# A two-layer hybrid trunk with mixture-of-experts: router logits taken from the residual stream, selection moved ahead of the gate weights

## The chip, the core and the metric

One Trainium2 chip, of which one core runs the whole program. The metric is device time of one execution in microseconds (us), from the first to the last instruction with what lies around them; lower is better.

## The reference

256 tokens (128 prompt tokens, 128 sample tokens, 1024 features) go through two layers. Each layer has a mixer (layer 0: a state-space scan beside windowed attention; layer 1: gated linear attention) and a hierarchical mixture of experts. Everything is float32. The part that matters here:

```python
def modulate(x, norm_w, shift, scale):          # shift, scale: from an adaLN product, per request group
    return rms_norm(x, norm_w) * (1 + scale) + shift

def hier_moe(h, w_rg, b_rg, w_re, b_re, w_gate, w_up, w_down):
    g_logit = t @ w_rg + b_rg                    # 4 groups
    g_sel   = argmax(g_logit);  g_prob = softmax(g_logit)[g_sel]
    e_logit = (t @ w_re + b_re)[group g_sel]     # 4 experts of that group
    top_v, top_i = top_k(softmax(e_logit), 2);   top_v /= sum(top_v)
    combine = one_hot(g_sel) x local(top_v) x g_prob           # (token, 16 experts)
    act = silu(t @ w_gate[e]) * (t @ w_up[e]) * combine        # 1024 -> 512
    return sum over e of act @ w_down[e]                       # 512 -> 1024

x = x + gate2 * hier_moe(modulate(x, norm_ffn_w, shift2, scale2), ...)
```

## The kernel before, in words

The program is written engine by engine (TensorE, VectorE, ScalarE, GpSimd and the queue of SyncE that issues the weight loads), and semaphores, written `S("name")`, order the engines. Each engine works through its list strictly in order. `xT` holds the residual stream with features on partitions (8 tiles `k` of 128 x 256 tokens), `hT` the normalised input of a sub-layer, `ps` the eight PSUM banks. `mm` is a float32 matrix product, which the trace shows as two MATMUL records (line L302); `turn` is a 128x128 transpose (L461, one record).

**The adaLN products.** `ada(i)`, i up to 39, multiplies one 1 MiB slice of `w_ada` by the condition vector. They depend on nothing but their weights and fill gaps of TensorE. Eight make a unit; `ada_turn` and `ada_mods` turn a finished unit into shifts and scales (`mods`). Unit 5 (i = 32 to 39) is needed only at the end of layer 0's experts.

**Norm and router before.** At the end of a mixer, `add_out` or `residual` writes `xT` tile by tile (semaphore `x_ready`). ScalarE squares each tile, TensorE sums the squares (`sums(k)` in layer 0, `norm(3)` in layer 1), ScalarE takes the root (L1115), VectorE the reciprocal of all 128x256 values (L1429), then 16 products (L1439) with 16 additions on ScalarE (L1122) make `hT`. Only then `narrow` multiplies `hT` by the router's weights `wr`; a copy and a `fold` product give the logits with tokens on partitions, and VectorE goes through the selection in `moe(l)`: some 35 operations of 8 to 40 elements (`step` makes each wait for the one before). They compute the softmax values and the combine weights along with the choice (`SEL`). From `SEL` TensorE makes each token's rank in its expert, VectorE builds the dispatch masks `DISP` and the weighted ones `DISW` (64 slots per expert, all 16 experts: four operations of 128x1024), and TensorE `gather`s the tokens of the first pair of experts. Beside that it transposes `hT` to tokens on partitions (`xtok`), and `DISW` to `CT`, which `scatter` uses. It also writes zeros into banks 4 to 7, where `scatter` accumulates.

**The experts.** Eight pairs of experts per layer: `gate_or_up` twice, `gather` of the next pair, `scatter` of the pair before, `down`. The twelve 1 MiB weight tiles of a pair have twelve homes; a tile of the next pair is loaded when TensorE has used its predecessor (`slot_used`; SyncE, L373). The first twelve tiles of a layer are loaded ahead (`first_load`, L347); in layer 0 six of them take over the ring slots that `ada(34)` to `ada(39)` free.

Of the kernel before, what the change touches and what calls it, by code (L numbers as in the profile page):

```python
# [23 lines left out]
P = 128  # L24
# [38 lines left out]
def constants():  # L63
# [33 lines left out]
(LG, GMAX, OHG, GEX, EPR, EL, EMX, OH1, P2, M2, OH2, DEN, GPR, LOC, CMB, VAL, VMX, SEL, RK, CNT) = \  # L97
    (0, 40, 48, 56, 64, 96, 104, 120, 128, 136, 144, 152, 156, 160, 192, 224, 232, 256, 288, 320)


def build(nc, A, O):
    with ExitStack() as ctx:
# [76 lines left out]
        HT = W(5)[:, 0:FE].rearrange("p (f c) -> p f c", f=FT)  # L179

# [103 lines left out]

        def ada_bank(unit):

            return 3 if unit == 5 else 7
# [165 lines left out]


        @block.tensor
        def _(pe):
# [24 lines left out]
            def ada(i):  # L481

                n, k = a_pos(i), i % KT
                if k == 0 and i >= 0:
                    pe.wait_ge(S("mods"), i // KT + 1)
                wait_landed(pe, n)
                for j in range(4):
                    last = mm(pe, ps[32 * j:32 * j + 32, ada_bank((i + KT) // KT), :], csilu[:, k, :], homes[home[n]][:, j * 512:(j + 1) * 512], k == 0, k == KT - 1)
                used(last)

            def ada_turn(unit):

                pe.wait_ge(S("ada_copied"), unit + 1)
                for c in range(4):
                    last = mm(pe, ps[:, ada_bank(unit), 8 * c:8 * c + 8], asum[:, c * P:(c + 1) * P], pick, True, True)
                last.then_inc(S("ada_turned"), 1)
# [7 lines left out]
            def wait_h(i, k):  # L504

                pe.wait_ge(S("h_ready"), (i * KT + k + 1) * NS)
# [35 lines left out]
            def even():  # L542
# [258 lines left out]
                def sums(k):  # L801
                    pe.wait_ge(S("sq"), KT + k + 1)
                    return mm(pe, ps[:, 0, 0:T], C(MEAN_D), hT[:, k, :], k == 0, k == KT - 1)
# [11 lines left out]
                sums(4)  # L815
                sums(5)
                sums(6)
                sums(7).then_inc(S("ss"), 1)
                for i in range(32, 36):
                    ada(i)  # L820
# [79 lines left out]
            def moe(l):  # L900
                narrow(2 * l + 1, wr[:, l])
                if l == 0:
                    ada(36)
                pe.wait_ge(S("parts_copied"), 2 * l + 2)
                for s in range(NS):
                    last = mm(pe, ps[:, 0, T + 32 * s:T + 32 * s + 32], PARTIAL[:, tk(s)], fold[:, :], True, True)
                last.then_inc(S("logits"), 1)

                if l == 0:
                    for i in range(37, 40):  # L910
                        ada(i)
                pe.wait_ge(S("set_up"), SET_UP)
                for b in range(8):
                    mm(pe, ps[:, 4 + b // 2, (b % 2) * T:(b % 2 + 1) * T], C(IDENT), zero, b % 2 == 0, True, shared=True)
                if l == 0:
                    ada_turn(5)
# [3 lines left out]
                mm(pe, ps[:, 1, 0:16], C(LT), sel[0], True, True)  # L920
                mm(pe, ps[:, 1, 16:32], C(ONES), sel[0], True, False)
                mm(pe, ps[:, 1, 16:32], C(LT), sel[1], False, True)
                mm(pe, ps[:, 1, 32:48], C(ONES), sel[0], True, False)
                mm(pe, ps[:, 1, 32:48], C(ONES), sel[1], False, True).then_inc(S("rank_raw"), 1)

                for g in range(4):
                    if g == 1:
                        pe.wait_ge(S("rank_read"), l + 1)
                    if g == 3:
                        pe.wait_ge(S("mods"), 6)  # L930
                    for k in range(4):
                        last = turn(ps[:, g, k * P:(k + 1) * P], hT[:, (g % 2) * 4 + k, tk(g // 2)])
                    last.then_inc(S("htok_raw"), 1)
# [39 lines left out]
                def scatter(i):  # L973

                    for m in range(KT):
                        last = mm(pe, ps[:, 4 + m // 2, (m % 2) * T:(m % 2 + 1) * T], YS[:, m * P:(m + 1) * P],
                                  CT[:, bass.ds(i, 1), :], False, False, shared=True)
                    last.then_inc(S("scattered"), 1)

                def pair(i, first=False, final=False):  # L980
# [7 lines left out]
                    if first:  # L988
                        pe.wait_ge(S("ct"), 4 * l + 1)
# [13 lines left out]
                    last.then_inc(S("ht_raw"), 1)  # L1003
                    if not first:
                        scatter(i - 1)
# [4 lines left out]

                pe.wait_ge(S("disp"), l + 1)
                pe.wait_ge(S("htok"), 4 * l + 4)
                gather(0)

                for q in range(4):
                    if q == 2:
                        pe.wait_ge(S("hg"), l * PAIRS * 2 + 2)
                    for i in range(4 * q, 4 * q + 4):
                        last = turn(ps[:, (q + 2) % 4, (i % 4) * P:(i % 4 + 1) * P], DISW[:, (i % 2) * D + (i // 2) * P:(i % 2) * D + (i // 2 + 1) * P])
                    last.then_inc(S("ct_raw"), 1)  # L1020
                pair(0, first=True)
                with pe.Fori(1, PAIRS - 1) as i:
                    pair(i)
# [52 lines left out]
            norm(3)  # L1076
# [10 lines left out]
        def _(act):  # L1087
# [19 lines left out]
            def norm(i):  # L1107
                if i == 3:
                    act.wait_ge(S("gla_stored"), 32)
                for k in range(KT):  # L1110
# [3 lines left out]
                act.wait_ge(S("ss"), i + 1)  # L1114
                act.activation(rstd[:, 0, :], ps[:, 0, 0:T], ACT.Sqrt, bias=eps[:, :]).then_inc(S("rms"), 1)  # L1115
                if i < 4:

                    l, c = i // 2, 24 * (i % 2)
                    for k in range(KT):
                        act.wait_ge(S("h_scaled"), i * KT + k + 1)  # L1120
                        for s in range(NS):
                            act.activation(hT[:, k, tk(s)], hT[:, k, tk(s)], ACT.Identity, bias=mods[:, l, c + k, s:s + 1]).then_inc(S("h_ready"), 1)  # L1122
# [182 lines left out]
            def moe(l):  # L1305
                act.wait_ge(S("g_sub"), l + 1)
                act.activation(tiny[:, GEX:GEX + 8], tiny[:, GEX:GEX + 8], ACT.Exp).then_inc(S("g_exp"), 1)
                act.wait_ge(S("e_sub"), l + 1)
                act.activation(tiny[:, EL:EL + 8], tiny[:, EL:EL + 8], ACT.Exp).then_inc(S("e_exp"), 1)
                if l == 0:  # L1310
                    ada_copy(5)
                for g in range(4):
                    act.wait_ge(S("htok_raw"), 4 * l + g + 1)
                    by_row = xtok[:, g // 2, :].rearrange("t (k b p) -> t b p k", k=KT, b=KT)[:, 4 * (g % 2):4 * (g % 2) + 4]
                    act.activation(by_row, ps[:, g, :].rearrange("t (b p k) -> t b p k", b=4, k=KT), ACT.Copy).then_inc(S("htok"), 1)
# [11 lines left out]
                def pair(i, first=False, final=False):  # L1327
# [3 lines left out]

                    act.wait_ge(S("slot_used"), i * (2 * PER_EXPERT) + (base + 4))
                    act.activation(SIL, ps[:, 2, :], ACT.Silu).then_inc(S("sil"), 1)
                    if not final:
# [3 lines left out]

                hg(l * PAIRS + 1)
                for q in range(4):  # L1340
# [560 lines left out]
```

## Time and profile before

| | us |
|---|---|
| median of 3 runs (1081.25 to 1084.53) | 1083.6 |
| the profiled execution | 1084.59 |
| its span, first to last instruction | 1082.5 |
| busy in the span: TensorE | 1000.4 (92%) |
| VectorE | 282.6 (26%) |
| ScalarE | 201.8 (19%) |
| GpSimd | 35.4 (3%) |

A profile lists each engine's instructions with start and duration, and says what ended an engine's idle time. PE is TensorE, PEld its weight loads, DVE VectorE, ACT ScalarE, POOL GpSimd, SPq the queue that issues loads. PEclk is the granted TensorE clock (1.00 is 2.4 GHz, 0.50 is 1.2 GHz). Times are us from the start of the span unless ns is written. Rows of a timeline merge neighbouring instructions of one kind ("x16").

### The profile page before, as it was taken

To read this page: it belongs to the slowest core of one execution; us is meant where nothing else is said; L and a number is where in the kernel's file an instruction comes from. 1 tells how busy PE (TensorE), PEld (TensorE's weight loads), DVE (VectorE), ACT (ScalarE), POOL (GpSimd) and SP (SyncE) were. 2 spreads that over 40 slices of the span, in tenths; PEclk is the share of its full clock that TensorE was granted. 3 is DMA by queue.
4 is the path that set the end of the run, shared out by engine and by line. 5 is a ranking of instruction groups with operands and counts; after the bars stand their busy time and mean duration, and the time that the engine had idled before them with its cause. 6 is when DMAs were issued, how large, how long until landed. Compare 5 with 4: busy or idle time off the path is not lost.

```text
span 1082.5 us, 12931 instructions
## 1 busy us (share of the span) xinstructions
PE 1000.4 (92%) x5294; PEld 631.5 (58%) x5294; DVE 282.6 (26%) x578; ACT 201.8 (19%) x406; POOL 35.4 (3%) x35
## 2 busy tenths in 40 slices
PE   5899999999998999999996999779877999999994
PEld 2677757767775444444443888559746444444433
DVE  2456542343326000000004100470544000000003
ACT  2224231322214100000003101400132000000002
POOL 0602120000000000000000000000000000000000
PEclk9899999999999999999999999775898999999997
DMA  9986456585787799999996444010055999999960
GB/s 368 336 313 224 157 203 234 198 322 208 289 320 296 321 424 424 424 424 424 425 418 207 132 148 148 0 40 0 1 233 238 420 424 424 425 423 425 423 289 39
DMA packets 81665, 302.84 MB, mean 280 GB/s; under 512 B 5261, under 2 KB 49047, under 8 KB 50903
## 3 DMA queue, kind: packets, MB, share of 16 engines
q1 hardware_dynamic: 73808, 295.91, 69.3%
q10 hardware_dynamic: 7047, 5.49, 1.6%
q0 software_dynamic: 768, 0.83, 0.3%
q8 instruction: 32, 0.52, 0.2%
q14 instruction: 10, 0.08, 0.0%
HBM read 298.81 MB, written 3.41 MB: 279 GB/s over the span
## 4 chain that ended last, share of the span: by engine, by line
PE 88%; DVE 6%; ACT 2%; DMA 2%; issue 1%; SPq 1%; DVEq 0%; ACTq 0%
PE ps L302 86%; PE ps L461 2%; DMA conv<-in_w_ada_dram 2%; DVE rstd L1429 1%; DVE wide L1806 0%; DVE wide L1804 0%; SPq L320 0%; ACT L1115 0%; DVE conv L1702 0%; DVE hT L1439 0%; DVE hT L1435 0%; ACT hT L1122 0%; DVE wide L1677 0%; DVE wide L1676 0%; DVE wide L1695 0%
## 5 line engine op out<-in xcount | busy, mean ns | idle before, releaser
L302 PE MATMUL ps<-ring,wide 128*64 128x512 f32 x768 | 171.0, 594 | 1.5 <-ACT wide L1337 1.5
L302 PE MATMUL ps<-hT,ring 128*128 128x256 f32 x576 | 127.7, 381 | 0.0
L302 PEld LDWEIGHTS ps<-hT,ring 128*128 128x128 f32 x576 | 108.5, 190 | 19.7 <-issue 5.4
L302 PEld LDWEIGHTS ps<-ring,wide 128*64 128x64 f32 x768 | 53.7, 137 | 107.1 <-issue 105.1
L302 PE MATMUL ps<-conv,wide 128*64 128x512 f32 x384 | 112.6, 593 | 0.0
L302 PE MATMUL ps<-wide 128*128 (+4 forms) x512 | 85.7, 336 | 2.1 <-DVE wide L1818 1.6
L302 PEld LDWEIGHTS ps<-wide 128*128 128x128 f32 (+1 forms) x512 | 73.1, 188 | 11.4 <-DVE wide L1818 3.4
L302 PEld LDWEIGHTS ps<-conv,wide 128*64 128x64 f32 x384 | 35.7, 137 | 72.3 <-issue 72.3
L1826 DVE TENSOR_TENSOR wide<-wide,ps 128x512 f32<-128x512 f32 x16 | 16.8, 1052 | 213.1 <-PE ps L302 213.1
L302 PEld LDWEIGHTS ps<-wide,xtok 128*128 128x128 f32 x512 | 61.6, 201 | 17.7 <-issue 11.4
L302 PE MATMUL ps<-wide,xtok 128*128 (+1 forms) x512 | 64.7, 287 | 5.8 <-DVE wide L1806 5.8
L302 PE MATMUL ps<-zs,wide 128*64 128x512 f32 x128 | 57.5, 592 | 0.0
L302 PE MATMUL ps<-yatt,wide 128*64 128x512 f32 x128 | 57.5, 592 | 0.0
L302 PE MATMUL ps<-qT,wide 128*64 128x512 f32 x128 | 57.5, 592 | 0.0
L302 PE MATMUL ps<-yatt,ring 128*128 128x256 f32 x256 | 56.1, 380 | 1.0 <-DVE yatt L1738 1.0
L302 PE MATMUL ps<-ring,hT 128*128 128x256 f32 x256 | 56.1, 380 | 0.0
L302 PEld LDWEIGHTS ps<-yatt,ring 128*128 128x128 f32 x256 | 48.5, 190 | 8.0 <-issue 1.5
L1818 DVE COPY wide<-ps 128x512 f32<-128x512 f32 x16 | 11.1, 691 | 160.9 <-PE ps L302 160.9
L302 PEld LDWEIGHTS ps<-ring,hT 128*128 128x128 f32 x256 | 48.5, 190 | 7.8 <-ACT conv L1139 0.8
L302 PE MATMUL ps<-ring,csilu 128*32 128x512 f32 x352 | 44.2, 600 | 2.4 <-DMA ring<-in_w_ada_dram 1.3
L302 PEld LDWEIGHTS ps<-zs,wide 128*64 128x64 f32 x128 | 17.5, 137 | 36.5 <-issue 36.5
L1320 ACT ACTIVATE wide<-ps 128x512 f32<-128x512 f32 x16 | 9.6, 597 | 153.4 <-PE ps L302 153.4
(264 smaller groups left out, 993.5 us busy)
## 6 DMA issues: line engine op xcount, KB each, us to landing
ring<-in_w_down_exp_dram SPq DMA_DIRECT2D x64, 1024.0 KB, 12.9
conv<-in_w_gate_exp_dram SPq DMA_DIRECT2D x48, 1024.0 KB, 13.5
ring<-in_w_ada_dram SPq DMA_DIRECT2D x44, 1024.0 KB, 8.2
ring<-in_w_up_exp_dram SPq DMA_DIRECT2D x32, 1024.0 KB, 18.2
qT<-in_w_gate_exp_dram SPq DMA_DIRECT2D x16, 1024.0 KB, 16.0
zs<-in_w_up_exp_dram SPq DMA_DIRECT2D x16, 1024.0 KB, 15.9
yatt<-in_w_up_exp_dram SPq DMA_DIRECT2D x16, 1024.0 KB, 17.3
ring<-in_w_in_even_dram SPq DMA_DIRECT2D x14, 1024.0 KB, 6.8
```

Source lines behind the costliest of these rows:

```text
L302: return pe.matmul(out, lhsT, rhs, start=first, stop=last, skip_group_check=shared)
L461: return pe.transpose(out, in_, cst[0:n, IDENT, 0:n])
L1320: act.activation(W(1)[:, 0:512], ps[:, 0, :], ACT.Copy).then_inc(S("hg"), 1)
L1429: step(dve.reciprocal(rstd[:, 0, :], rstd[:, 0, :]))
L1818: dve.tensor_copy(YS[:, 512:1024], ps[:, 1, :]).then_inc(S("ys"), 1)
L1826: tt(rows_of(HACT), row_order(SIL), row_order(ps[:, 3, :]), ALU.mult).then_inc(S("hact"), 1)
```

## The change

The router's logits are no longer taken from the finished `hT`. The norm is a factor per token, so TensorE multiplies the raw `xT` by router weights that carry the scale (`WRG`), and the factor is applied to the logits afterwards; the shift's part of the logits is a product of `wr` with the shift, folded in as a bias (`FOLDB`). Sums of squares come out with tokens on partitions (two columns per 128 tokens). GpSimd multiplies `xT` by the scale (`XG`), VectorE multiplies that by the norm factor, which TensorE spreads over partitions, and the shift is added on ScalarE (prompt) and GpSimd (sample). On VectorE all that `SEL` needs comes first; softmax values, combine weights and `DISW` follow after the masks of the first two experts. `DISW`'s transposes and `ada_turn(5)` move into the first pair of experts; the zero products go (the first `scatter`, now in an unrolled `pair(1)`, begins its banks). Before every norm but the first, ScalarE runs one throw-away root ahead of the squares. The adaLN products 32 to 39 are spread over layer 0's router by `fill`; in layer 1 `fill` does nothing.

```diff
# TensorE
+            def stat(l, k):
+                pe.wait_ge(S("sq"), KT * i + k + 1)
+                for s in range(NS):
+                    last = mm(pe, ps[:, 0, 2 * s:2 * s + 2], hT[:, k, tk(s)], C(MEAN_D)[:, 0:2], k == 0 and s == 0, k == KT - 1, shared=True)
...
+            def raw_logits(l, k):
+                pe.wait_ge(S("x_ready"), KT * i + k + 1)
+                for s in range(NS):
+                    mm(pe, ps[32 * j:32 * j + 32, 3, tk(s)], WRG[:, s, k, :], xT[:, k, tk(s)], k < 4 and s == 0, k >= 4, shared=True)
+                last = mm(pe, ps[32 * j:32 * j + 32, 3, T:T + NS], wr[:, l, k, :], mods[:, l, 24 + k, :], False, k >= 4, shared=True)
...
-                sums(0)
-                sums(1)
+                tail(0)
+                tail(1)
                 out(6)
-                sums(2)
-                sums(3)
+                tail(2)
+                tail(3)
                 out(7)
...
-                for i in range(32, 36):
-                    ada(i)
+                for k in range(4, KT):
+                    tail(k)
...
             def moe(l):
-                narrow(2 * l + 1, wr[:, l])
+                if l:
+                    for k in range(KT):
+                        stat(l, k)
+                        raw_logits(l, k)
+                fill(32, 33)
                 pe.wait_ge(S("parts_copied"), 2 * l + 2)
                 for s in range(NS):
+                    mm(pe, ps[:, 4, 32 * s:32 * s + 32], PARTS2[:, tk(s)], fold[:, :], True, True)
+                pe.wait_ge(S("fold_bias"), l + 1)
+                mm(pe, ps[:, 4, 64:128], C(ONES), FOLDB, True, True).then_inc(S("logits"), 1)
+                fill(33, 34)
+                pe.wait_ge(S("rstd_tok"), l + 1)
+                for s in range(NS):
+                    last = mm(pe, ps[:, 5, tk(s)], tiny[:, RTOK + 2 * s:RTOK + 2 * s + 1].broadcast_to([P, P]), C(IDENT), True, True)
+                last.then_inc(S("rstd_all"), 1)
+                fill(34, 36)
+                for n, g in enumerate(TOK_ORDER):        # hT to tokens on partitions, four groups
...
-                for b in range(8):
-                    mm(pe, ps[:, 4 + b // 2, (b % 2) * T:(b % 2 + 1) * T], C(IDENT), zero, b % 2 == 0, True, shared=True)
...
                     gate_or_up(2, x, base, wait, used)
                     if first:
-                        pe.wait_ge(S("ct"), 4 * l + 2)
+                        if l == 0:
+                            ada_turn(5)
+                        pe.wait_ge(S("dispw"), l + 1)
+                        turn_weights(0)
+                        turn_weights(1)
                     gate_or_up(3, x, base + 4, wait, used)
+                    if first:
+                        turn_weights(2)
+                        turn_weights(3)
                     if first:
                         pe.wait_ge(S("ct"), 4 * l + 4)
# GpSimd
+                for k in range(KT):
+                    pool.wait_ge(S("x_ready"), (2 * l + 1) * KT + k + 1)
+                    pool.tensor_tensor(XG[:, k, :]..., xT[:, k, :]..., mods[:, l, 32 + k, :]..., ALU.mult).then_inc(S("xg"), 1)
+                for a in range(2):
+                    pool.wait_ge(S("h_mult"), 2 * l + a + 1)
+                    pool.tensor_tensor(hT[:, 4 * a:4 * a + 4, tk(1)], hT[:, 4 * a:4 * a + 4, tk(1)], mods[...], ALU.add).then_inc(S("h_sample"), 1)
# ScalarE
+                if i:
+                    act.activation(tiny[:, RMS:RMS + 1], eps[:, :], ACT.Sqrt).then_inc(S("sqrt_table"), 1)
# VectorE
+            def router_norm(l):
+                dve.tensor_copy(PARTS2, ps[:, 3, 0:T + NS]).then_inc(S("parts_copied"), 1)
+                step(ts(FOLDB[:, 0:32], fold[:, :], PARTS2[:, T:T + 1], None, ALU.mult))
+                ts(FOLDB[:, 32:64], fold[:, :], PARTS2[:, T + 1:T + 2], None, ALU.mult).then_inc(S("fold_bias"), 1)
+                dve.reciprocal(tiny[:, RTOK:RTOK + 4], tiny[:, RMS:RMS + 4]).then_inc(S("rstd_tok"), 1)
...
+                for s in range(NS):
+                    step(stt(lg[:, s, :], ps[:, 4, 32 * s:32 * s + 20], tiny[:, RTOK + 2 * s:RTOK + 2 * s + 1], lb[:, s, :], ALU.mult, ALU.add))
+                dve.wait_ge(S("rstd_all"), l + 1)
+                for a in range(2):
+                    dve.wait_ge(S("xg"), 8 * l + 4 * a + 4)
+                    tt(hT[:, 4 * a:4 * a + 4, :], XG[:, 4 * a:4 * a + 4, :], ps[:, 5, 0:T]..., ALU.mult).then_inc(S("h_mult"), 1)
...
+                dispatch(0, 2, 0, NS).then_inc(S("disp"), 1)
```

## Rows read from the trace of the kernel before

**Rows 1.** Stretches of the span: busy us per engine, PEclk, DMA share, GB/s.

```profile
400.00:450.00 50.00, 50.00 (x250) 21.09 (x250) 3.47 (x5) 3.47 (x6) 0.00 (x0) 1.00 1.01 424
```

**Rows 2.** Chain of work that ended last, first expert loop: start, us, what.

```profile
396.96 27.97 PE ps L302 x144
```

**Rows 3.** Timeline of layer 0's router: start us, us, engine, what.

```profile
310.13 7.07 PE L302 MATMUL ps<-yatt,ring 128*128 128x256 f32 x32
...
317.03 1.03 PE L302 MATMUL ps<-hT,cst 128*128 128x256 f32 x4
...
319.75 3.64 PE L302 MATMUL ps<-ring,csilu 128*32 128x512 f32 x32
...
324.34 5.24 ACT L1122 ACTIVATE hT<-hT,mods 128x128 f32<-128x128 f32 x16 [2.67 <-DVE hT L1439]
...
334.77 0.17 DVE L1745 TENSOR_TENSOR tiny<-tiny 128x8 f32<-128x8 f32 x1 [0.23 <-DVE tiny L1772]
...
338.59 0.18 DVE L1787 TENSOR_TENSOR tiny<-tiny 128x16 f32<-128x16 f32 x1
...
338.82 1.29 PE L302 MATMUL ps<-tiny,cst 128*128 128x16 f32 x10
...
340.63 3.74 ACT L1315 ACTIVATE xtok<-ps 128x512 f32<-128x512 f32 x4 [5.58 <-PE ps L461]
...
345.76 5.47 PE L302 MATMUL ps<-wide,xtok 128*128 128x128 f32 x32 [3.56 <-DVE wide L1806]
...
351.07 2.04 PE L461 MATMUL ps<-cst,wide 128*128 128x128 f32 x16
...
351.27 0.69 DVE L1814 COPY wide<-ps 128x512 f32<-128x512 f32 x1 [5.56 <-PE ps L302]
351.76 2.06 ACT L1342 ACTIVATE wide<-ps 128x512 f32<-128x512 f32 x4
...
353.04 4.08 PE L302 MATMUL ps<-conv,wide 128*64 128x512 f32 x17
```

**Rows 4.** Timeline of layer 1's router, the same columns.

```profile
796.69 5.15 PE L302 MATMUL ps<-hT,cst 128*128 128x256 f32 x16 [1.34 <-ACT hT L1112]
...
833.41 4.08 PE L302 MATMUL ps<-conv,wide 128*64 128x512 f32 x17
```

**Rows 5.** Timeline of the expert loop: first streamed load, a gather, the last down projection.

```profile
356.88 3.75 SPq L373 DMA_DIRECT2D conv<-in_w_gate_exp_dram  x3
...
449.51 3.84 PE L302 MATMUL ps<-wide,xtok 128*128 x32
...
568.56 7.09 PE L302 MATMUL ps<-ring,wide 128*64 128x512 f32 x32
```

**Rows 6.** Windows of 1 us in layer 1's router: busy us, PEclk, DMA share, GB/s.

```profile
803.00:804.00 1.00, 0.00 (x0) 1.00 1.02 434
...
807.00:808.00 1.00, 1.00 (x4) 0.50 0.99 418
...
810.00:811.00 1.00, 0.99 (x5) 0.96 0.97 410
```

**Rows 7.** Timeline of ScalarE at the end of layer 0.

```profile
587.89 1.28 ACT L1115 ACT_TABLE_LOAD   x1 [0.84 <-PE ps L302]
```

**Rows 8.** Timeline of VectorE and GpSimd side by side.

```profile
114.47 3.61 POOL L443 TENSOR_TENSOR conv<-cst,tiny 128x2048 f32<-128x2048 f32 x1 [4.57 <-PE ps L302]
...
115.21 0.19 DVE L1415 TENSOR_TENSOR mods<-ps,feat 128x32 f32<-128x32 f32 x1 [2.25 <-PE ps L302]
115.44 3.72 DVE L1510 TENSOR_TENSOR wide<-wide,tiny 128x1024 f32<-128x1024 f32 x1
```

**Rows 9.** Groups of DVE instructions by line and shape: busy, mean ns, idle before.

```profile
L1582 DVE TENSOR_TENSOR wide<-ps,cst 128x1024 f32<-128x1024 f32 x1 | 1.2, 1215 | 0.0
```

**Rows 10.** Timeline of TensorE: narrow products with every operand ready.

```profile
60.20 1.07 PE L302 MATMUL ps<-hT,wdt 128*32 128x256 f32 x16
...
300.60 0.95 PE L302 MATMUL ps<-cst,rstd 128*128 128x8 f32 x8
```

More of the change, by code:

```diff
@@ L799, in even, with tail @@
                 attend(5)
-                def sums(k):
-                    pe.wait_ge(S("sq"), KT + k + 1)
-                    return mm(pe, ps[:, 0, 0:T], C(MEAN_D), hT[:, k, :], k == 0, k == KT - 1)
+                def tail(k):
+                    stat(0, k)
+                    raw_logits(0, k)
                 out(4)
@@ new lines, in moe @@
+                last.then_inc(S("rstd_all"), 1)
+                fill(34, 36)
+                for n, g in enumerate(TOK_ORDER):
+                    s, a = g // 2, g % 2
+                    if s:
+                        pe.wait_ge(S("h_sample"), 2 * l + a + 1)
+                    else:
+                        pe.wait_ge(S("h_prompt"), 8 * l + 4 * a + 4)
+                    for k in range(4):
+                        last = turn(ps[:, TOK_BANK[n], k * P:(k + 1) * P], hT[:, 4 * a + k, tk(s)])
+                    last.then_inc(S("htok_raw"), 1)
+                    if n == 1:
+                        fill(36, 37)
@@ L926, in moe @@
[L926 to L933, printed above, removed]
+                mm(pe, ps[:, 6, 0:16], C(LT), sel[0], True, True)
+                mm(pe, ps[:, 6, 16:32], C(ONES), sel[0], True, False)
@@ L1009, in pair, with turn_weights @@
                     down(0, [HT[:, :, a * CAP:(a + 1) * CAP] for a in range(2)], base + 8, wait, used)
+                def turn_weights(q):
+                    if q == 3:
+                        pe.wait_ge(S("ct"), 4 * l + 1)
+                    for i in range(4 * q, 4 * q + 4):
+                        last = turn(ps[:, CT_BANK[q], (i % 4) * P:(i % 4 + 1) * P], DISW[:, (i % 2) * D + (i // 2) * P:(i % 2) * D + (i // 2 + 1) * P])
+                    last.then_inc(S("ct_raw"), 1)
                 pe.wait_ge(S("disp"), l + 1)
@@ L1013, in moe @@
                 gather(0)
[L1015 to L1020, printed above, removed]
+                fill(39, 40)
                 pair(0, first=True)
-                with pe.Fori(1, PAIRS - 1) as i:
+                pair(1, begin=True)
+                with pe.Fori(2, PAIRS - 1) as i:
                     pair(i)
@@ L1075, in _ @@
             odd()
-            norm(3)
             moe(1)
@@ L1308, in moe @@
                 act.wait_ge(S("e_sub"), l + 1)
[L1309 to L1315, printed above, removed]
+                act.activation(tiny[:, EX:EX + 8], tiny[:, EX:EX + 8], ACT.Exp).then_inc(S("e_exp"), 1)
                 base = pos[f"moe{l}"]
@@ L1792, in moe @@
-                last.then_inc(S("sel"), 1)
-                dve.wait_ge(S("sel"), l + 1)
+                step(of_group(CMB, LOC))
+                hg(l * PAIRS + 1)
+                dve.wait_ge(S("disp"), l + 1)
+                step(weighted(0))
+                weighted(1).then_inc(S("dispw"), 1)
                 if l == 0:
                     ada_mods(5)
-                dve.wait_ge(S("rank_raw"), l + 1)
-                step(stt(tiny[:, RK:RK + 32], tiny[:, SEL:SEL + 32], -FAR, ps[:, 1, 0:32], ALU.mult, ALU.add))
@@ L1865, in _ @@
             even()
-            norm(1)
             moe(0)
```

214 lines of the change are left out of this document (127 added, 87 removed).

## The prediction

> **What bounds the kernel.** I read the page's busy times first; they name TensorE, but an average over the span says little about one stage, so next come the stretches. In the expert loop TensorE is busy all the time and the DMA engines are as well, at 424 GB/s [rows 1]: either could be the bound. The chain of waits decides it: there the loop is TensorE and nothing else, 27.97 us in a piece and about 28.4 with the four transposes between pieces, and no DMA appears [rows 2]. So a loop that starts earlier ends earlier, as long as the weights keep up.
>
> Between mixer and loop it is different. In layer 0 the last output product ends at 310.13 + 7.07 = 317.20 and the first expert product starts at 353.04: 35.8 us, of which TensorE has little of its own to do [rows 3]. In layer 1 TensorE starts on the squares at 796.69 and on the experts at 833.41: 36.7 us [rows 4]. Here a chain of small steps over four engines sets the time: root, reciprocal, 16 products and additions, logits, some 35 small VectorE operations, ranks, four mask operations, gather. The reader should see that VectorE's 20 starts from 334.77 to 338.59 are 0.20 us apart whatever they do [rows 3]; so what counts is how many stand before `SEL`. I compute the new start of pair 0 in each layer, then what pair 0 itself gets longer.
>
> **New sums and logits.** A tail per tile is `stat` (four records with 128-wide weights and 2 columns) and `raw_logits` (four records of 128 columns, two of 2). Nearest rows: 8 records of 8 columns took 0.95 us, 0.12 each; 16 records with 32-wide weights took 1.07, or 0.07 each, but spread over four column groups, while one tile uses one group [rows 10]. The dearest are the rank products, 0.13 each [rows 3]. That bounds a tail at 0.8 (ten records at 0.07 to 0.12) and 1.3 (ten at 0.13); I take 1.0, since one group runs alone. Before, two tiles cost 1.03 [rows 3], so a tail is 0.5 dearer. In layer 0 four tails stand ahead of the last output product: it ends at 317.20 + 2.0 = 319.2. Four more follow: T = 323.2. The residual of the last two tiles and their squares are ready some 2 us after that product and hide under the first two of these tails. In layer 1 eight tails start at 796.69, as the sums do now [rows 4], and end at T = 804.7. The residual feeds a tile each 0.65 us, so TensorE is late here, not VectorE. `router_weights` (two operations of 256, about 0.4 each) fall where VectorE waits for output products, and cost nothing; without that cover 0.8.
>
> **From T to pair 0, layer 1.** Copy of 258 columns and hand-off 0.55 (0.69 for 512 [rows 3]). Fold and bias product, six records, 0.8. Three small VectorE steps, 0.7. Two products of 1024 elements with one operand in PSUM at 1.215 [rows 9], 2.45. The reciprocal of 4 values and the token factor's spreading run beside these. Then 20 small steps to `SEL` at 0.20, 4.0.
>
> GpSimd adds the sample's shift meanwhile: 512 elements, by 3.61 us for 2048 [rows 8] about 0.9. Its second addition starts when VectorE starts on the selection. While GpSimd's product ran (114.47 to 118.08), VectorE's operation of two SBUF operands took 3.72 us, three times the 1.215 of its size, and one with an operand in PSUM took 0.19, its usual [rows 8, 9]. A 0.16 us reduce stands first, then an operation with two SBUF operands waits for GpSimd: 0.8 more, in each layer. Bounds 0 and 1.6 (GpSimd starts late or runs twice as long). The Trainium skill, "SBUF — State Buffer", section "Who interferes with whom", says the same of such pairs and adds that whichever is issued first holds the port for the whole instruction; by it, an addition issued after VectorE's first two-operand step would wait itself and the total would be 1.6 lower, 1062.6. The trace agrees with the blocking and does not show the other order.
>
> The multiplications by the scale (8 of 256 elements, 0.45 each by that GpSimd row) read `x_ready` as it comes and are done before VectorE asks. They run against the residual, whose operations take one operand from PSUM, so I price them at nothing. If they blocked the residual after all, it would be at most 8 x 0.45 = 3.6 in layer 1.
>
> Ranks and hand-off 1.4 [rows 3]. Rank operation and the masks of two experts (256 elements, 0.4) 0.7; before, all four mask operations of 1.2 stood here. Gather 5.47, as it takes now: at full clock it is 3.84 [rows 3, 5], but TensorE has been waiting, and in this router TensorE stands idle at 803 with the clock still granted at 1.00, works from 806, and at 807 has 0.50 (1.2 GHz) [rows 6]. The change leaves similar gaps. Copy and hand-off 0.75 [rows 3]. Sum 17.65: pair 0 starts at 822.35, against 833.41: **11.05 earlier**.
>
> The other branch to the gather: eight additions on ScalarE at 0.33 and four copies of 0.94 [rows 3] follow the first of the two products, which ends at 804.7 + 3.3 = 808.0; 2.6 and 3.8 later it is 814.4, 1.7 before the masks. That is its cover; each further us is then late one for one. The rest on VectorE (two masks of 896 elements at 1.1, ten small steps at 0.2: 4.3 us) hides under the gather.
>
> **Layer 0** has the same sum with these differences. TensorE is kept busy by the adaLN products (0.91 each, 3.64 for four [rows 3]), so the gather is 3.84: -1.6. The products cost +0.35 before the fold, +0.8 before the spreading, +0.2 after the ranks; VectorE's 4.3 outlast the shorter gather, +0.3. Sum 17.7: pair 0 at 340.9, against 353.04, **12.1 earlier**. The zero products and the transposes of `DISW` (2.04) no longer stand in front.
>
> **What pair 0 gets longer.** Sixteen transposes at 2.04 for 16 [rows 3] now stand after gate and after up. After the last four TensorE waits for ScalarE's copy, 2.06 for four [rows 3], so 0.5 and two hand-offs: 0.7. VectorE's weighted masks (2.5) hide under the gate products, which take 7 us. Layer 0 also has `ada_turn(5)` here, eight records, 0.95 [rows 10]. So +3.7 in layer 0 and +2.75 in layer 1. **Net 8.4 and 8.3.**
>
> **Root tables.** After layer 0's experts ScalarE loads a table for 1.28 us between the sums and the root [rows 7]; it is so again before the final norm. The throw-away root moves the load into a time in which ScalarE waits for the residual: 1.3 each, 2.6 (nothing, if it had no such wait). The reciprocal then comes that much earlier.
>
> **Loads.** SyncE's order is unchanged. `ada(39)` is now used after the gather, at 340.9, so the last of layer 0's first twelve tiles is issued then; its `down` needs it some 23 us later. The streamed 84 tiles of a layer, 88.1 MB at 424 GB/s [rows 1], take 207.7 us. They start at 356.88 [rows 5] and so end at about 565 to 566; the last `down` starts at 568.56 [rows 5] and needs the last tiles 3.5 later. They start when the gate products of pair 0 are done, so they move with pair 0. In layer 1 the first twelve tiles occupy the DMA until about 826.7 (29.7 us from 797), and pair 0 frees its first home at 825.9: 0.8 of the spare is used, and pair 0's 2.75 gives more back.
>
> **Sum.** 8.4 + 8.3 + 2.6 = 19.3. The profiled execution's own time is 1084.6, so 1065.3; it lies 1.0 above the median of 1083.6, so 1064.3, and I say 1064. Bounds: sixteen tails, -3.2 to +4.8; GpSimd's lock, -1.6 to +1.6; clock in layer 1, -1.2 (gather at full clock, then VectorE's 4.3 limits) to +3 (ranks and the first 3 us of the gate at half rate). Together 1058 to 1073.
>
> **Rivals.** (1) The stream of weights sets the end. For: DMA is saturated in the loop, and only about 4 us of spare is left at its end. Against: the stream's start is tied to pair 0. If layer 0's late first tiles held the stream back so that only the spare is gained there, 4 instead of 8.4: 1068.5. Or the token branch through ScalarE and GpSimd comes after the masks, by 2 to 3 us in each layer: 1068 to 1070. Chance 0.18 for a smaller gain of these kinds, 1068 to 1074.
> (2) The parts I priced high are cheap: tails overlap in the column groups, no lock, full clock: 1055 to 1060. Chance 0.09.
> (3) The early logits do not bring the selection forward by what I say, because pair 0 gives it all back: TensorE, in order, stands at `turn_weights` or at `ct` until VectorE and ScalarE are through. The wait would have to be 8 us in each layer, where the weighted masks are ready 4 us before they are needed: 1081 to 1085. Chance 0.04.
> (4) Slower: TensorE, idle in layer 1's router, keeps the 1.2 GHz level into the experts. A pair of 28.4 us then costs 28.4 more; it outweighs the 19.3 once the low level lasts about 39 us of the loop, and over one pair's work gives 1064 + 28 = 1092. Against: the low stretch shown here is over at 810, where the clock is 0.96 [rows 6], after some 3 us with TensorE at work, and the gather alone gives it longer. Chance 0.04.
> The forecast, 1058 to 1068, has 0.65. A change of 0.3% (3.2 us) is what a measurement of this kernel can tell from none; (3) and (4) give the chances of same and slower, the rest is faster, 0.92. The range 1058 to 1072 leaves out (3), (4), most of (2) and the end of (1).
>
> **What would show it.** Pair 0's first expert product near 341 in layer 0 and, with layer 0's 8.4 and one table load taken off, near 812.6 in layer 1; tails of 1.0; `SEL` about 8.5 after T; a first small VectorE operation of 0.9 beside GpSimd; pair 0 longer by 3.7 and 2.75; root right after the sums in both later norms. The prediction is wrong if a DMA wait appears in the loop's chain, if the gather waits for ScalarE's token copies, or if the tails run at half clock (T would be 8 later in layer 1).

## The result: about half of the forecast gain, and the profile after

The changed kernel takes 1074.05 us (median of 4 runs, 1071.42 to 1074.73) against 1083.97 for the kernel before beside it: ratio 0.9913, 95% interval 0.9893 to 0.9932. It is faster by 9.9 us where 19.6 were forecast, and 1074 lies outside the range of 1058 to 1072. The profiled execution took 1074.47 with a span of 1072.2, 10.3 less than before.

Following the start of pair 0 and the start of the residual additions through both spans says where the 10.3 us come from:

| stretch | forecast | measured |
|---|---|---|
| layer 0, mixer to pair 0 (353.04 to 340.97) | 12.1 | 12.07 |
| layer 0's experts get longer (next residual 581.35 to 573.18) | -3.7 | -3.90 |
| layer 1's mixer, root table (next residual 795.39 to 785.06) | 1.3 | 2.16 |
| **layer 1, residual to pair 0 (833.41 to 821.25)** | **11.05** | **1.83** |
| layer 1's experts get longer (last residual 1061.45 to 1052.31) | -2.75 | -3.02 |
| final norm, root table | 1.3 | 1.16 |
| sum | 19.3 | 10.30 |

The residual additions that bound the stretches start here before the change:

```profile
581.35 5.25 DVE L1448 SCALAR_TENSOR_TENSOR xT<-ps,mods,xT 128x128 f32<-128x128 f32 x16 [4.94 <-issue]
...
795.39 5.25 DVE L1448 SCALAR_TENSOR_TENSOR xT<-ps,mods,xT 128x128 f32<-128x128 f32 x16 [16.70 <-PE ps L302]
...
1061.45 5.25 DVE L1448 SCALAR_TENSOR_TENSOR xT<-ps,mods,xT 128x128 f32<-128x128 f32 x16 [4.67 <-PE ps L302]
```

After it they start at 785.06 (shown below) and here:

```profile
573.18 5.25 DVE L1549 SCALAR_TENSOR_TENSOR xT<-ps,mods,xT 128x128 f32<-128x128 f32 x16 [4.94 <-issue]
...
1052.31 5.25 DVE L1549 SCALAR_TENSOR_TENSOR xT<-ps,mods,xT 128x128 f32<-128x128 f32 x16 [4.68 <-PE ps L307]
```

Five of six lines came out within 1 us; the fourth lost 9.2 of 11.05. Layer 0's router after the change, to be read against [rows 3]:

```profile
320.41 0.62 PE L307 MATMUL ps<-xT,wide 128*32 128x128 f32 x4
...
321.00 0.61 PE L307 MATMUL ps<-cst,hT 128*128 128x2 f32 x4
...
323.13 0.20 PE L307 MATMUL ps<-mods,wr 128*32 128x2 f32 x2
...
329.21 1.04 DVE L1849 TENSOR_TENSOR tiny<-tiny 128x8 f32<-128x8 f32 x1
...
333.99 1.29 PE L307 MATMUL ps<-tiny,cst 128*128 128x16 f32 x10 [0.54 <-DVE tiny L1872]
...
336.21 3.84 PE L307 MATMUL ps<-wide,xtok 128*128 128x128 f32 x32
...
340.97 4.08 PE L307 MATMUL ps<-conv,wide 128*64 128x512 f32 x17
```

A tail here is four records for the squares, four for the logits and two for the shift, one every 1.13 us. T, the end of the last, is 323.33, and pair 0 follows 17.64 later (17.7 forecast). Layer 1's router, the same columns, against [rows 4]:

```profile
785.06 5.25 DVE L1549 SCALAR_TENSOR_TENSOR xT<-ps,mods,xT 128x128 f32<-128x128 f32 x16 [15.91 <-PE ps L307]
...
786.30 0.61 PE L307 MATMUL ps<-cst,hT 128*128 128x2 f32 x4 [1.28 <-ACT hT L1172]
...
788.74 1.02 PE L307 MATMUL ps<-cst,hT 128*128 128x2 f32 x4
...
789.68 1.06 PE L307 MATMUL ps<-xT,wide 128*32 128x128 f32 x4
...
800.51 0.26 PE L307 MATMUL ps<-mods,wr 128*32 128x2 f32 x2
...
811.21 2.32 PE L307 MATMUL ps<-tiny,cst 128*128 128x16 f32 x10 [0.97 <-DVE tiny L1872]
...
814.35 6.05 PE L307 MATMUL ps<-wide,xtok 128*128 128x128 f32 x32 [0.82 <-DVE wide L1889]
...
821.25 4.08 PE L307 MATMUL ps<-conv,wide 128*64 128x512 f32 x17 [0.85 <-DVE wide L1885]
```

The first tail takes what layer 0's take; from the third on the same records take 1.02 and 1.06 in place of 0.61 and 0.62. T is 800.77, 15.71 after the residual's start (9.3 forecast), and pair 0 comes 20.48 after T (17.65): 6.4 and 2.8 too much, the 9.2. Windows of TensorE in this stretch (length, busy us with the number of records, PEclk, DMA share, GB/s):

```profile
786.00:788.00 2.00, 1.70 (x15) 1.00 0.92 250
788.00:790.00 2.00, 2.00 (x13) 0.57 1.01 418
790.00:792.00 2.00, 2.00 (x12) 0.50 1.02 430
...
816.00:818.00 2.00, 2.00 (x11) 0.50 0.20 82
818.00:820.00 2.00, 2.00 (x15) 0.75 0.02 8
```

The granted clock is at its 1.2 GHz level (0.50) from about 788 to 819, with TensorE's records busy for most of that. Before the change it was low three times in this router, each time after TensorE had been idle: around 807 [rows 6], from 820 to 823 and from 827 to 830.

```profile
821.00:822.00 1.00, 1.00 (x6) 0.50 0.99 418
...
829.00:830.00 1.00, 1.00 (x7) 0.50 0.00 0
```

In layer 0's router after the change it stays 1.00 in every window from 312 to 350. The experts are as they were; the chain of waits there (start, us, what):

```profile
838.14 3.85 PE ps L307 x32
...
868.18 27.97 PE ps L307 x144
```

It has no DMA in it, and a piece takes 27.97, as in [rows 2]. In the norms between, ScalarE now reads:

```profile
568.49 1.28 ACT L1169 ACT_TABLE_LOAD   x1 [0.34 <-issue]
...
579.73 0.47 ACT L1182 ACTIVATE rstd<-ps,eps 128x256 f32<-128x256 f32 x1 [0.85 <-PE ps L307]
```

The table load of [rows 7] stands where ScalarE waits for the residual, and the root follows the sums.

### The profile page after: what moved, and what is told of

It reads as the page before. It is cut to its first block, busy times and chain, and to the rows that moved or that the text cites. A ratio compares the mean times of both kernels' runs of the same rounds, so it can differ in the third digit from the quotient of the medians.

```text
span 1072.2 us, 13056 instructions
## 1 busy us (share of the span) xinstructions
PE 999.7 (93%) x5370; PEld 640.2 (60%) x5370; DVE 277.5 (26%) x556; ACT 196.4 (18%) x394; POOL 49.4 (5%) x55
## 4 chain that ended last, share of the span: by engine, by line
PE 87%; DVE 6%; DMA 4%; ACT 2%; issue 1%; SPq 1%; DVEq 0%; ACTq 0%
PE ps L307 84%; PE ps L482 2%; DMA ring<-in_w_in_even_dram 2%; DMA conv<-in_w_ada_dram 2%; DVE hT L1543 0%; SPq L325 0%; DVE rstd L1502 0%; DVE conv L1804 0%; DVE hT L1508 0%; DVE tiny L1849 0%; DVE wide L1779 0%; DVE wide L1793 0%; DVE wide L1792 0%; DVE wide L1778 0%; DVE wide L1797 0%
## 5 line engine op out<-in xcount | busy, mean ns | idle before, releaser
L468 POOL TENSOR_TENSOR wide<-xT,mods 128x256 f32<-128x256 f32 x16 | 9.7, 612 | 625.1 <-DVE xT L1549 455.7
```

Of the source, the lines that this page charges most:

```text
L468: pool.tensor_tensor(XG[:, k, :].rearrange("p (s t) -> p s t", s=NS), xT[:, k, :].rearrange("p (s t) -> p s t", s=NS), mods[:, l, 32 + k, ...
```

## The experiments

What has to be told apart: the low clock follows from the narrow products alone (theory N), or from the 1.28 us in which TensorE waits for the first square (rival G), or the 9 us have another cause. All were timed against the kernel before on the same chip (its medians there 1083.2 to 1085.0). The tails' clock and "residual to pair 0", first residual operation to first expert product, are taken in layer 1 of the profiled execution.

| kernel | us, median | ratio to before | tails' clock | residual to pair 0 |
|---|---|---|---|---|
| before | 1083.97 | | 1.00 | 38.02 |
| changed | 1074.05 | 0.9913 (0.9893 to 0.9932) | 0.50 | 36.19 |
| changed, again | 1075.0 | 0.9918 (0.9904 to 0.9933) | 0.50 | 36.19 |
| wide sums, one execution | 1068.3 | | 1.00 | 29.22 |
| wide sums, timed | 1068.74 | 0.9858 (0.9841 to 0.9874) | 1.00 | 30.05 |
| gap filled, one execution | 1069.92 | | 1.00 | 29.86 |
| gap filled, timed | 1069.18 | 0.9858 (0.9843 to 0.9873) | 1.00 | 29.96 |
| grouped logits | 1069.6 | 0.9856 (0.9839 to 0.9872) | 0.50 | 28.90 |
| waits filled | 1071.42 | 0.9886 (0.9848 to 0.9925) | 1.00 | 27.97 |
| gap filled, held between, waits filled | 1070.01 | 0.9873 (0.9858 to 0.9888) | 1.00 | 30.99 |
| grouped, gap and waits filled | 1069.76 | 0.9872 (0.9857 to 0.9888) | 1.00, then 0.50 | 26.24 |
| gap and waits filled | 1067.83 | 0.9857 (0.9840 to 0.9874) | 1.00 | 27.97 |
| the same, no throw-away root | 1069.4 | 0.9869 (0.9852 to 0.9886) | 1.00 | 27.97 |
| gap and waits filled, lock and `ct` | 1063.97 | 0.9828 (0.9812 to 0.9844) | 1.00 | 27.36 |

**Wide sums.** Layer 1's squares are summed by products of 256 columns again, the logits' products stay as they are. The factor per token then is not the norm's, which this kernel leaves out.

```diff
-                        stat(l, k)
+                        last = mm(pe, ps[:, 0, 0:T], C(MEAN_D), hT[:, k, :], k == 0, k == KT - 1)
```

> Layer 1's sums of squares as in the kernel before (two records of 256 columns per tile, 0.5 us) in place of stat's four records of 2 columns, which take as long; the raw logits stay. It leaves out the norm factor per token: every token of layer 1's expert stage gets that of one token. Theory N (the clock falls because the tails keep TensorE busy with products of few columns): the granted clock stays at 1.00 longer than the 788 of the changed kernel, and the eight tails, 14.5 us from the first square, take 9 to 11, so 3.5 to 5.5 us off the time (about 1069). Rival G (the 1.3 us without work before the first square drops the clock): it falls at the same place, tails 13 to 14.5, time within 1.5 of 1074. Rival X (the tails wait for GpSimd or VectorE, clock or not): no change, and waits between the tails.

> Layer 1's squares are summed in products of 256 columns again, while the 1.3 us wait before the first square stays and the logits' narrow products stay too; the norm's factor per token comes out wrong in layer 1 (left out). What is open: the wait was there in the first look at this kernel and the clock did not fall until 799, in the changed kernel it fell at 788. Theory B, it takes the wait and the narrow squares together: the clock stays at 1.00 through the tails in every execution, all times within 1.5 us of the 1068.3 of the first look. Theory C, after such a wait the level falls in some executions whatever follows: at half clock a wide sum and its logits take about 2.1 us in place of 1.3, some 6 us in eight tails, so single times spread from 1068 to 1074, as with the fill alone (1067.3 to 1075.8).

The second text is for the same kernel over four more executions: 1067.8 to 1070.49. Its timeline and windows:

```profile
785.85 0.70 PE L307 MATMUL ps<-hT,cst 128*128 128x256 f32 x2 [1.28 <-ACT hT L1175]
...
794.38 0.70 PE L307 MATMUL ps<-hT,cst 128*128 128x256 f32 x2
```

```profile
788.00:790.00 2.00, 2.00 (x15) 1.00 1.01 414
...
800.00:802.00 2.00, 1.25 (x8) 0.83 1.00 422
```

The same wait of 1.28 stands before the first sum, and the clock holds through eight tails, as theory N of the first expectation had it and against G. It falls only at 801 (799 in the single execution), after TensorE has been idle in the waits behind the logits. All five times lie within 2.2 us of the single execution's 1068.3 (1.5 expected), none near 1074: theory B of the second expectation, against C. The kernel before has the same picture: a wait of 1.34 ahead of 256-column sums [rows 4], and 1.00 until the stretch of [rows 6].

**Gap filled.** The squares stay narrow; two products into an unused bank, 512 and 256 columns, stand in the wait.

```diff
+                    warm(512, 1)     # identity x constants, result unused
+                    warm(256, 1)
                     for k in range(KT):
                         stat(l, k)
```

> Only the 1.3 us between layer 1's last output product and the first square are filled, with two throw-away products (512 and 256 columns). Rival G: the clock stays at 1.00 through the tails, which take 9 instead of 14.5, 1068 to 1069. Theory N: the clock still falls, a few us later at most; tails 12 to 14.5, time 1072 to 1074.

> Only the 1.3 us before layer 1's first square filled with throw-away products, over more executions. Rival G (the gap decides): all executions have their tails at full clock and lie within 2 us of 1070. Theory N: the spread stays, with some executions 4 to 6 us above others.

Four more executions gave 1066.77 to 1070.45. Windows of the single one:

```profile
788.00:790.00 2.00, 2.00 (x17) 1.00 0.91 274
...
796.00:798.00 2.00, 1.38 (x14) 1.00 1.01 414
...
800.00:802.00 2.00, 0.00 (x0) 0.66 1.02 430
802.00:804.00 2.00, 1.66 (x8) 0.50 1.00 422
```

All eight tails run at 1.00: residual to the copy of the logits 10.46 in both profiles, against 15.84. So these tails do not bring the low level by themselves, and N falls for them. From 801 on, after a wait of TensorE, the clock is at 0.50 again: ranks take 2.31 and the gather 5.81, nearly what they take in the changed kernel (2.32 and 6.05). T to pair 0 is 19.5 here, so the waits behind the logits cost their part even when the tails run at full clock.

**The changed kernel again**, to see whether the low level in the tails comes in every execution.

> The changed kernel once more, unchanged. A single execution of the kernel with the fill had its tails, which that edit does not touch, at full clock (10.5 us from the residual's start to the logits' copy, where the changed kernel took 15.8). Theory N in its new form (whether the clock falls within the tails differs from execution to execution, since their products of few columns leave it undecided): times spread over some 6 us, 1068 to 1075. Rival (the changed kernel always has them at half clock, the fill protects them somehow): all within 2 us of 1074.

Five executions took 1073.13 to 1076.8, with mean granted clocks over the whole execution of 0.939 to 0.947; the profile shows 0.70 at 788 and 0.50 from 790 to 818. The wide spread that theory N expected is not there: no execution of the nine timed of this kernel came below 1071.4. Two of the nine have a trace; that the tails were low in the other seven as well is likely by their times, and not shown.

**Grouped logits.** Four squares in a row, then the logits of the four tiles, whose products lie in four column groups.

```diff
-                    for k in range(KT):
-                        stat(l, k)
-                        raw_logits(l, k)
+                    for g in range(2):
+                        for k in range(4 * g, 4 * g + 4):
+                            stat(l, k)
+                        raw_group(l, g)      # products by s, then by k
```

> In layer 1 the sums of four tiles come first and then the raw logits of the four together, so that their products, which write four different groups of 32 partitions, can run side by side; same products, none added. Theory N with the tails as the bound: at half clock eight stat at 0.95 and two groups at 1.5 to 1.7 make 11 instead of 14.5, so 3 to 4 us less, about 1070.5; at full clock VectorE's residual would set the pace and it would be 7 less. Rival X (what they wait for is not TensorE): no change.

```profile
788.44 3.10 PE L307 MATMUL ps<-cst,hT 128*128 128x2 f32 x16 [1.28 <-ACT hT L1188]
791.48 1.08 PE L307 MATMUL ps<-xT,wide 128*32 128x128 f32 x16
792.33 0.28 PE L307 MATMUL ps<-mods,wr 128*32 128x2 f32 x8
```

Sixteen logit records of four tiles take 1.08, as many us as four records of one tile at this clock (1.06): they overlap between column groups. So residual to copy is 10.16 with the clock at 0.50 from 790. This is a way round the cost, not its cause.

**Waits filled.** Layer 0's adaLN products give TensorE work in the router's waits; here layer 1 gets products of the same shape, unused, in their places.

```diff
                     if l == 0:
                         ada(i)
+                    else:
+                        for j in range(4):
+                            mm(pe, ps[32 * j:32 * j + 32, 7, :], csilu[:, 0, :], cst[:, 0:4, :]..., True, True)
```

> In layer 1 the fill does throw-away products of the size of the adaLN ones (8 records of 512 columns, 1.06 us at full clock) at the same eight places as in layer 0. Tails are as before it, at half clock. Theory N: the clock is back within 3 to 4 us of the first of them, so from the end of the tails to pair 0 it takes 17.7 as in layer 0 instead of 20.5: 2 to 3 us less, about 1071.5. Rival: the throw-away products stand in the way in TensorE's queue and eat what the clock gives, within 1 us of 1074.

Single times were 1067.29, 1068.43, 1074.41 and 1075.81, two groups, so the median's nearness to the 1071.5 expected is an accident. The profiled one is that of 1068.43:

```profile
788.76 0.61 PE L307 MATMUL ps<-cst,hT 128*128 128x2 f32 x4 [1.28 <-ACT hT L1175]
...
796.64 0.61 PE L307 MATMUL ps<-cst,hT 128*128 128x2 f32 x4
```

This edit does not touch the tails or the wait ahead of them, and yet all tails are at full clock here. So the wait with narrow products behind it does not bring the low level in each execution; the two slower times are what the changed kernel's tails would give (their mean granted clocks are 0.947 and 0.950, against 0.956 and 0.960 of the two faster), but have no trace. Why the profiled execution escaped, and whether the filled waits had a part in it, was not tested. After the tails the filled waits do what they should: gather 3.84, pair 0 17.52 after the copy.

**Gap and waits filled**, both edits together.

> The gap before layer 1's first square filled, and the fill in layer 1's waits; nothing between the tails. If the clock is the whole of what the prediction missed: residual to logits 10.5, logits to pair 0 17.5 (the sum had 9.3 + 17.65), 2 us below the kernel with the gap alone (1069), so 1067, spread below 2 us. If the clock falls in the tails all the same: 1070 to 1074.

```profile
785.30 1.45 PE L307 MATMUL ps<-cst 128*128 128x512 f32 x4
786.75 0.61 PE L307 MATMUL ps<-cst,hT 128*128 128x2 f32 x4
...
795.63 0.20 PE L307 MATMUL ps<-mods,wr 128*32 128x2 f32 x2
...
806.50 1.29 PE L307 MATMUL ps<-tiny,cst 128*128 128x16 f32 x10 [0.55 <-DVE tiny L1881]
...
808.71 3.84 PE L307 MATMUL ps<-wide,xtok 128*128 128x128 f32 x32
...
813.48 2.80 PE L307 MATMUL ps<-conv,wide 128*64 128x512 f32 x12
```

1066.6 to 1068.07 in the rounds, 1.5 us between the ends, and 1.00 in every window from 780 to 822. T is 795.83: 10.32 after the residual's start at 785.51 (9.3 forecast), and T to pair 0 is 17.65, the forecast's figure. The clock's part of the missing 9.2 is 36.19 - 27.97 = 8.2 by the rows; the medians of the two kernels lie 6.2 apart (1074.05 and 1067.83), and the profiled execution of this one was its fastest.

**Held between.** Each tail but the last also gets an unused product of 256 columns behind it.

```diff
                         raw_logits(l, k)
+                        if k % 1 == 0 and k < KT - 1:
+                            warm(256, 1)
```

> The gap filled, a throw-away product of 256 columns (0.45 us) after each of layer 1's tails but the last, and the fill in the waits after them. It costs 7 x 0.45 = 3.2 us of TensorE on the path. Theory N: the clock stays at 1.00 in every execution, tails and throw-away products take 12.5 instead of 14.5 at half clock (or 9.2 at full), from logits to pair 0 17.6: all executions within 2 us of 1070 to 1071, the spread gone. If the clock were not what costs the time, this would be 3 us slower than the changed kernel.

1069.12 to 1070.06, 0.9 between the ends, at 1.00 throughout; the tails now cost 13.48 to the copy. It buys nothing that filling gap and waits did not give, and costs 3.0 by the rows (30.99 for 27.97); the medians lie 2.2 apart, with ratios whose intervals overlap.

**Grouped, gap and waits filled:** three of the edits above in one kernel.

> Logits of four tiles side by side, the gap filled and the fill in layer 1's waits. Theory N: at full clock the residual sets the pace (last square at 6.1 us after its start), so residual to logits takes 7.5 to 8 instead of 15.7, and logits to pair 0 17.6 instead of 20.4: 10 us less than the changed kernel at half clock, 1063 to 1065, and where the clock falls in the tails all the same, 3 more. Rival X (the path does not run through TensorE's tails): no more than the fill alone gives, 1068 to 1070.

```profile
790.81 0.65 PE L307 MATMUL ps<-xT,wide 128*32 128x128 f32 x16
```

```profile
794.00:796.00 2.00, 2.00 (x24) 0.50 1.01 430
```

Residual to copy is 7.42, the shortest. But although the wait is filled, the windows at 792, 794 and 796 show 0.90, 0.50 and 0.74: behind rows of sixteen 2-column records the low level came after all. It lasts into the products behind the tails, so logits to pair 0 takes 18.82 instead of 17.51. Three of four times are 1069.2 to 1070.33, one 1066.35 (the profiled one), where 1063 to 1065, or 3 more at the low level, were expected. A filled wait is thus no sure remedy.

**No throw-away root**, on top of gap and waits filled: it stays only ahead of the two router norms.

```diff
-                if i:
+                if i % 2:
                     act.activation(tiny[:, RMS:RMS + 1], eps[:, :], ACT.Sqrt)
```

> gap_fill, with the throw-away root taken away before the two later full norms (after layer 0's experts, before the outputs). Theory of the prediction: the table's load comes back onto the path, 1.28 each, 2.6 slower than gap_fill. What the profile after adds: with 1.3 us more wait the clock falls before layer 1's first projection, another 0.5 to 0.9; so 2.6 to 3.5 slower, 1069.6 to 1070.5. Rival (something else was waited for there): no change.

```profile
579.74 1.28 ACT L1191 ACT_TABLE_LOAD   x1 [0.84 <-PE ps L307]
...
1053.28 1.28 ACT L1191 ACT_TABLE_LOAD   x1 [1.06 <-PE ps L307]
```

Both loads are back between sums and root. First sum to projections is 16.02 against 14.29, final norm to root 6.82 against 5.32: 3.2 by the rows (2.6 forecast), of which 0.44 is a narrow product at a lower clock (5.61 for 5.17). The medians differ by 1.6, and their ratios' intervals overlap, so the time alone would not settle it.

**Lock and `ct`.** On top of gap and waits filled: the sample's shift of tiles 4 to 7 goes from GpSimd to ScalarE, and TensorE waits for the second copies of `CT` ahead of their first use in `scatter`, not ahead of the second `gather`.

```diff
# GpSimd
-                for a in range(2):
+                for a in range(1):
                     pool.wait_ge(S("h_mult"), 2 * l + a + 1)
# ScalarE
+                    for k in range(4, KT):
+                        act.activation(hT[:, k, tk(1)], hT[:, k, tk(1)], ACT.Identity, bias=mods[:, i // 2, 24 + k, 1:2]).then_inc(S("h_shift"), 1)
# TensorE, pair 0
-                    if first:
-                        pe.wait_ge(S("ct"), 4 * l + 4)
...
+                        pe.wait_ge(S("ct"), 4 * l + 4)      # ahead of scatter
```

> gap_fill with two edits. The sample's shift of the last four tiles goes from GpSimd to ScalarE (four more additions of 0.31): VectorE's first small operation with two SBUF operands should take 0.17 instead of 1.04, ranks start 0.87 earlier in layer 1 and 0.55 in layer 0, where the adaLN product then stands before them. And pair 0 waits for ScalarE's copies of the transposed weights only before the first scatter, not before the gather: 0.74 less idle in each layer. Together 2.9 below gap_fill, 1064. Rival for the first: ScalarE's token copies come 0.9 later and the gather waits for them instead, so the lock gives nothing; for the second: the copies are waited for later in pair 0.

```profile
798.39 1.04 POOL L472 TENSOR_TENSOR hT<-hT,mods 128x512 f32<-128x512 f32 x1 [9.11 <-DVE hT L1555]
...
799.55 0.17 DVE L1861 TENSOR_TENSOR tiny<-tiny 128x8 f32<-128x8 f32 x1
...
810.70 4.08 PE L307 MATMUL ps<-conv,wide 128*64 128x512 f32 x17
```

VectorE's first small two-operand operation takes 0.17 instead of 1.04. `SEL` comes 0.9 sooner, but the ranks stand behind a filling product on TensorE, so pair 0 comes 0.6 sooner after the residual, and the second gather starts 15.98 after pair 0 instead of 16.89. That is 1.5 in a layer, 3.0 in both; the median falls by 3.9, to 1063.97 (1063.26 to 1065.74), the lowest of all. It beats both kernels.

## Why the prediction was half right

**What bounds the kernel: right.** The loop is TensorE's, and layers start earlier by what the router gains, less what pair 0 gives back.

**New sums and logits: the step that failed.** "In layer 1 eight tails start at 796.69, as the sums do now [rows 4], and end at T = 804.7" takes layer 0's clock for layer 1's. The clock bound of -1.2 to +3 covered the ranks and the gate alone; that TensorE's work itself had become narrow, behind a wait that wide sums had stood behind until now, was weighed nowhere, and half-rate tails appear only among the signs of a wrong prediction, with no chance and no place in the range. The runs: 15.71 instead of 9.3, of which 5.4 is the clock (10.32 with the gap filled) and 1.0 the size of a tail, 1.13 instead of 1.0 (inside its bounds of 0.8 to 1.3). Another 2.8 of clock come after T. With gap and waits filled the rows are 1.0 from the sum in this layer; by the medians that kernel gains 15.4 of the 19.6 (1083.22 to 1067.83), and what the rest is was not traced.

**From T to pair 0: right in layer 0, wrong in layer 1's clock.** Layer 0 has 17.64 for 17.7. That layer 1 with gap and waits filled has the forecast's 17.65 to the digit is luck: the gather was priced at the low level (5.47) and is 3.84 there, while filling products that layer 1's sum did not have stand in the way, as the adaLN products do in layer 0. `SEL` comes 10.4 after T there (8.5 forecast, 9.3 with the lock's 0.8). Without filled waits, and with the tails at full clock, it is 18.2 to 19.6 in four profiles. In the changed kernel itself it is 20.48: the bound had ranks slower and the first 3 us of the gate, but the low level reached fold, spreading and transposes too and was over by 820, before the gate.

**GpSimd's lock: right.** Priced at 0.8 in each layer, it is 0.87 (1.04 against 0.17), and moving that addition away takes it to nothing. GpSimd's two additions run from 805.28 to 807.45 and the small operation from 806.44 to 807.48, so it waits for the whole second one. The Trainium skill, "SBUF — State Buffer", section "Who interferes with whom", has it so for a VectorE operation with two SBUF inputs beside a GpSimd operation that reads SBUF, and the trace agrees. The other order, in which that addition would wait, does not occur here. The multiplications by the scale cost nothing, as forecast: the residual beside them takes 5.25, as before.

**Layer 0: right.** 12.07 for 12.1, but 0.96 of it is a start that is that much earlier already at 299.64 for 300.60 [rows 10], ahead of the tails; the eight tails at 1.13 take the same 1.0 back. That the two cancel is luck: this start lies between 298.71 and 300.95 in the profiles of all the kernels here that share the code ahead of it, so part of the stretch is chance.

**What pair 0 gets longer: right.** 3.90 for 3.7 and 3.02 for 2.75. The wait at the second gather that the forecast put at 0.7 is 0.74, and it could have been saved.

**Root tables: right in place, size uncertain.** 2.6 forecast; 3.2 by the rows of the kernel without it, 1.6 by the medians. The 2.16 of the ledger's third line is not the table alone: the same stretch took 211.88 in the changed kernel and up to 213.93 in the others that keep this root (214.04 before).

**The rivals.** (1) There is no DMA wait in the loop's chain, and the gather waits for VectorE's masks, not for token copies; its times of 1068 to 1074 reach the result, but by a mechanism that was not at work. (2) and (3) did not happen. (4) had the right engine and stage but the wrong side: the 1.2 GHz level ends at 819, before pair 0 begins, and costs 8.2 us ahead of it. Its argument that the low stretch was over at 810 left out the two others of the same router, around 821 and 829.

**Open.** What brings the low level is not settled in full. With the wait and narrow squares behind it, the tails were at 0.50 in the profiles of the changed kernel (two) and of grouped logits, and at 1.00 in one with the waits filled; with the wait and 256-column sums they were always at 1.00 (before, and two profiles of wide sums); with the wait filled and tails one by one always at 1.00 (five profiles: two of gap filled, and gap and waits filled, without the root, with lock and `ct`). That wait and narrow products act together fits all of these but one. The kernel grouped, with gap and waits filled, does not fit either: it has no such wait, and the clock falls to 0.50 within its tails. Why these two differ was not shown; that the level falls in some executions and not in others is a rival that wide sums speaks against only for wide sums. What the tails would do with other lengths of wait was not tried.

## What to carry to other kernels

When a change makes TensorE's work cheaper by making its products narrow, price the stage at both clock levels as a case of its own: here a gain of 11 us shrank to 1.8, and unused wide products in a wait of 1.3 us gave back 6.2 by the rows (36.19 to 29.96), 4.9 by the medians. A stage that runs at 1.00 in one layer says little of the same code in another layer, where the neighbouring work (the output products between the tails, the adaLN products in the waits) is missing. Ledger the two profiles stage by stage before naming a cause: five lines of six closed within 1 us, which left one place to look.

## What the runs showed of the hardware that was not expected

TensorE's records can be busy without a break and the granted clock fall all the same: from 788 to 800 in the changed kernel every 2-us window shows 2.00 busy, with the clock at 0.57 in the first and at 0.50 in the rest. The overlap between column groups is there at both levels: sixteen logit records over four groups took 1.08 at 0.50 and 0.65 at 1.00, four in one group 1.06 and 0.62. And the clock returned to 1.00 at 819, in the gather of 128-column products, before the wide expert products began.
